# A new order for the front of an eight-core attention, gated delta rule and MLP kernel

### What does this kernel compute?

```python
h = rms_norm(x, norm_mix_w)
z = h @ w_in                     # aq, ak, av | dq, dk, dv | beta, decay | dz | gates
y_att = sliding_window_sink_attention(aq, ak, av, sinks)
dq, dk, dv = split(silu(causal_short_conv(dqkv, conv_w)))
dq, dk = l2_normalize(dq), l2_normalize(dk)          # 8 heads of 128
o = gated_delta_rule(dq, dk, dv, g, beta)            # chunks: L = beta k k^T decay, solve (I + L), scan over chunks
y_dn = rms(o) * dn_norm_w * silu(dz)
merged = g_att * (y_att @ w_branch_attn) + g_dn * (y_dn @ w_branch_delta)
x = x + merged @ w_out
x = x + square(relu(rms_norm(x, norm_mlp_w) @ w_mlp_up)) @ w_mlp_down
out = rms_norm(x, final_norm_w)
```

### Which lines change?

The lists of PE, ACT, DVE, POOL and SP are put into another order in the stretch ahead of the scan; the arithmetic stays. On POOL the decay weights are scaled first and the two multiplications of `own` move behind the third and fourth weight split. On PE the decay projection and sums come earlier, the grams use two bank pairs in turn, the key sums go to bank 2, and dz's slots come before gd's; the last two gd slots stand between `z32` and `uw32`. The attention transposes and the product move to the end of this stretch and into the scan. On ACT each `hi` stands ahead of the `tap0` that it followed, the decay exponentials and the copies of the key sums and of `aq` come earlier, the copy of `ga` later relative to the value blocks, and one table is loaded by hand. On DVE the scores of pairs 2 and 3 come before conv(9), the substitution is mixed with the blocks 10 to 14, and conv(15) and the softmax follow the two transposes. In the scan, one slot of bra moves behind the second state update. In `GROW` the place `arg` joins at slot 30 instead of 25. The diff, cut to its core, in the order GROW, POOL, PE, ACT, DVE (indentation reduced):

```diff
-GROW = [(23, (("late_ring", 0), ("raw", 0))),
-        (25, (("arg", 0),)),
+GROW = [(19, (("late_ring", 0), ("raw", 0))),
         (28, (("vtmp", 0),)),
         (29, (("dinv", 0),)),
-        (31, (("x", 0), ("v", 0), ("tt", 0))),
+        (30, (("arg", 0),)),
+        (32, (("x", 0), ("v", 0), ("tt", 0))),
         (37, (("x", 2 * D), ("v", 2 * D), ("k", 2 * D), ("tt", 2 * D)))]
 ADDED = [place for _, places in GROW for place in places]
...
-lo(0)
...
 pool.tensor_tensor(wbd, wbd, cols(par["mix"], KT, B32), ALU.mult).then_inc(wbd_ok, 1)
+lo(0)
 lo(1)
+lo(2)
...
 pool.tensor_tensor(own, xt[:, :, S - P:S], cols(par["mix"], KT), ALU.mult).then_inc(own_ok, 1)
+lo(3)
...
 pool.tensor_tensor(own, own, rstd_b[:, S - P:S].unsqueeze(1).to_broadcast([P, KT, P]), ALU.mult).then_inc(own_ok, 1)
-for b in range(2, N_KV):
+for b in range(4, N_KV):
...
-kv_block(0, range(4, 6))
 pe.wait_ge(wbd_ok, 1)
...
-kv_block(0, range(6, KT))
-kv_block(1, range(0, 4))
+kv_block(0, range(4, 6))
...
-kv_block(1, range(4, KT))
-kv_block(2, range(0, 4))
+kv_block(0, range(6, KT))
+kv_block(1, range(0, 3))
...
-kv_block(2, range(4, KT))
+kv_block(1, range(3, KT))
+kv_block(2)
 kv_block(3)
...
-    if p:
-        pe.wait_ge(l_ok, p)
+    if p == 1:
+        pe.wait_ge(gexp_ok, 5)
+        pe.wait_ge(sp_dve, 2)
+    if p >= 2:
+        pe.wait_ge(l_ok, p - 1)
...
-            m = pe.matmul(heads(4)[:, 4 * hh + t, :], kT[:, 2 * p + hh, tok], kT[:, 2 * p + hh, tok],
+            m = pe.matmul(heads(4 + 2 * (p % 2))[:, 4 * hh + t, :], kT[:, 2 * p + hh, tok], kT[:, 2 * p + hh, tok],
...
 pe.wait_ge(sq_ok, 1)
 key_square_rows(0)
+kv_block(5)
+key_square_cols(0)
+grams(0)
 own_slot("aq", 1)
-kv_block(5)
-pe.wait_ge(sp_dve, 2)
-key_square_cols(0)
+kv_block(6)
+key_pairs_t()
 own_slot("aq", 2)
-kv_block(6)
 own_slot("aq", 3)
-pe.wait_ge(kat_ok, 2)
...
+grams(1)
 kv_block(7)
+pe.wait_ge(acc_a, ACCS.index("aq") + 1)
+queries_t()
+grams(2)
 own_slot("ga", 0)
-grams(0)
+kv_block(8)
 own_slot("ga", 1)
...
-kv_block(8)
 pe.wait_ge(qat_ok, 1)
 key_square_rows(1)
-grams(1)
+grams(3)
+kv_block(9, range(0, 4))
+key_square_cols(1)
+kv_block(9, range(4, KT))
 own_slot("ga", 2)
-key_square_cols(1)
-kv_block(9)
-grams(2)
+kv_block(10)
+value_rows(0)
 own_slot("ga", 3)
-value_rows(0)
-kv_block(10)
-grams(3)
-own_slot("gd", 0)
+kv_block(11)
 value_rows(1)
-kv_block(11)
-own_slot("gd", 1)
+scores()
+own_slot("dz", 0)
+kv_block(12)
 value_rows(2)
-scores()
-kv_block(12)
-own_slot("gd", 2)
+own_slot("dz", 1)
...
-own_slot("dz", 3)
+own_slot("gd", 1)
...
 pe.wait_ge(xd_ok, 2)
 pe.wait_ge(scm_ok, 1)
 z32(0)
-pe.wait_ge(gexp_ok, 5)
...
 value_rows(7)
-pe.wait_ge(acc_a, ACCS.index("dz") + 1)
+own_slot("gd", 2)
+pe.wait_ge(conv_ok, N_KV)
 uw32(0)
+own_slot("gd", 3)
 pe.wait_ge(z_ok, 4)
-pe.wait_ge(pn_ok, 1)
...
-pe.wait_ge(vt_ok, NH)
 uw32(1)
-pe.wait_ge(pt_ok, 1)
 query_slot(0)
 z64(0)
 z64(1)
-pe.wait_ge(wb_ok, 2)
...
 z64(2)
 z64(3)
-pe.wait_ge(ya_ok, 1)
 u64(0)
 u64(1)
 query_slot(2)
+u64(2)
+u64(3)
 pe.wait_ge(z6_ok, NB)
 key_rows(0)
-u64(2)
-u64(3)
 query_slot(3)
-pe.wait_ge(u6_ok, 2)
+pe.wait_ge(u6_ok, NB)
 key_rows(1)
-pe.wait_ge(u6_ok, NB)
+pe.wait_ge(pn_ok, 1)
+for a in range(8):
+    m = pe.transpose(heads(2)[:, a, :], pr[:, a, :], ident)
+m.then_inc(pt_mm, 1)
+pe.wait_ge(tk_ok, 1)
...
 pe.wait_ge(acc_a, ACCS.index("dq_b") + 1)
 new_values(0)
-pe.wait_ge(tk_ok, 2)
+pe.wait_ge(pt_ok, 1)
...
+m.then_inc(pv_mm, 1)
+state_update(0)
+pe.wait_ge(tk_ok, 3)
+keys_state(1)
+pe.wait_ge(ya_ok, 1)
+folded("bra", folded_t(yt), 1, 0)
+new_values(1)
 for h in range(NH):
     m = pe.transpose(heads(2)[:, h, :], zq[:, P * h:P * h + P], ident)
 m.then_inc(qtr_mm, 1)
-pe.wait_ge(tk_ok, 3)
-folded("bra", folded_t(yt), 1, 0)
-state_update(0)
-keys_state(1)
+state_update(1)
 folded("bra", folded_t(yt), 1, 1)
-new_values(1)
-state_update(1)
-folded("bra", folded_t(yt), 1, 2)
 keys_state(2)
 new_values(2)
+folded("bra", folded_t(yt), 1, 2)
...
-hi(3)
-silu(0)
...
 act.dma_start(scr_g, g_rows).then_inc(g_out, 16)
+act.activation(e_g, ps[:, 6, 0:32], ACT.Exp).then_inc(gexp_ok, 1)
...
+hi(3)
 tap0(1)
+silu(0)
+silu(1)
 hi(4)
-silu(1)
+tap0(2)
...
 square(4)
-tap0(5)
-hi(7)
-silu(5)
 act.wait_ge(ksr_mm, 1)
 act.activation(ks_rows, ps[:, 2, :], ACT.Copy).then_inc(ksr_ok, 1)
+hi(7)
+tap0(5)
+for t in range(NB):
+    decay(t)
+silu(5)
 square(5)
...
-decay(0)
-decay(1)
+hi(8)
 tap0(6)
-hi(8)
-decay(2)
-decay(3)
+act.wait_ge(kat_mm, 1)
+act.activation(k_t2, ps[:, 2, 0:256], ACT.Copy).then_inc(kat_ok, 1)
+copy_acc("aq", zaq)
 silu(6)
 square(6)
-copy_acc("aq", zaq)
-act.wait_ge(kat_mm, 1)
-act.activation(k_t2, ps[:, 2, 0:256], ACT.Copy).then_inc(kat_ok, 1)
+diagonals(0)
+hi(9)
 tap0(7)
-hi(9)
...
-diagonals(0)
+diagonals(1)
+hi(10)
 tap0(8)
-hi(10)
...
-diagonals(1)
+hi(11)
+tap0(9)
 act.wait_ge(sc_dve, 4)
+act.preload_act_table_set("natural_log_exp_and_others")
 act.activation(ss, ss_e, ACT.Ln).then_inc(rs_ok, 1)
 act.wait_ge(rs_ok, 1)
 act.activation(ss, ss, ACT.Exp, scale=-0.5).then_inc(rs_ok, 1)
-tap0(9)
-hi(11)
+diagonals(2)
+diagonals(3)
 silu(9)
-diagonals(2)
+hi(12)
+tap0(10)
 value_out(0)
-tap0(10)
-hi(12)
+silu(10)
+hi(13)
+tap0(11)
 copy_acc("ga", ga)
 value_out(1)
-silu(10)
-diagonals(3)
-tap0(11)
-hi(13)
+silu(11)
+hi(14)
+tap0(12)
...
-hi(15)
-copy_acc("gd", gd)
...
 tap0(14)
-value_out(5)
 silu(14)
-act.wait_ge(pe_ok, 2)
-act.activation(pr, pr, ACT.Exp).then_inc(exp_ok, 1)
-act.activation(es, es, ACT.Exp).then_inc(exp_ok, 1)
-tap0(15)
-silu(15)
 act.wait_ge(own_mm, done("dz"))
 act.activation(dz, ps[:, ACC_BANK["dz"], :], ACT.Silu).then_inc(acc_a, 1)
+value_out(5)
 act.wait_ge(kv_mm, N_KV)
 act.dma_start(at, scr_g[24:32, C:P].unsqueeze(0).to_broadcast([P, NH, C])).then_inc(e_own_in, 16)
+tap0(15)
 value_out(6)
+silu(15)
...
 z_copies(0)
+z_copies(1)
 value_out(7)
-z_copies(1)
 uw_copies(0)
-act.wait_ge(pt_mm, 1)
-act.activation(pt, heads(6), ACT.Copy).then_inc(pt_ok, 1)
+copy_acc("gd", gd)
 uw_copies(1)
 z6_copy(0)
 z6_copy(1)
-act.wait_ge(pv_mm, 1)
...
+act.wait_ge(pe_ok, 2)
+act.activation(pr, pr, ACT.Exp).then_inc(exp_ok, 1)
+act.activation(es, es, ACT.Exp).then_inc(exp_ok, 1)
 u6_copy(0)
...
-conv(6)
+conv(4)
 differences(2)
 differences(3)
+conv(5)
 key_scales(0)
+scores_l(0)
+conv(6)
+scores_l(1)
 conv(7)
-scores_l(0)
 conv(8)
-scores_l(1)
 key_scales(1)
+scores_l(2)
+scores_l(3)
 dve.wait_ge(gexp_ok, 5)
 dve.wait_ge(sc_dve, 6)
 dve.tensor_tensor(acol, s_col, e_g, ALU.mult).then_inc(vcol_ok, 1)
+conv(9)
 dve.wait_ge(rs_ok, 2)
 dve.tensor_tensor(vcol, beta, ss, ALU.mult).then_inc(vcol_ok, 1)
-conv(9)
-scores_l(2)
-conv(10)
-scores_l(3)
...
-for j in range(0, 3):
+for j in range(0, 2):
     substitute(j)
-for n in range(4):
-    norm(11 + n)
-    substitute(3 + 6 * n)
-    taps(11 + n)
-    for j in range(4 + 6 * n, 9 + 6 * n):
+for n in range(5):
+    norm(10 + n)
+    substitute(2 + 6 * n)
+    taps(10 + n)
+    if n == 2:
+        dve.wait_ge(sc_mm, 1)
+        dve.scalar_tensor_tensor(out=pr, in0=heads(4), scalar=HD ** -0.5, in1=mat("key_mask"), op0=ALU.mult,
+                                 op1=ALU.add).then_inc(scm_ok, 1)
+    for j in range(3 + 6 * n, min(8 + 6 * n, B32 - 1)):
         substitute(j)
-for j in range(27, B32 - 1):
-    substitute(j)
-dve.wait_ge(sc_mm, 1)
-dve.scalar_tensor_tensor(out=pr, in0=heads(4), scalar=HD ** -0.5, in1=mat("key_mask"), op0=ALU.mult,
-                         op1=ALU.add).then_inc(scm_ok, 1)
+dve.wait_ge(sub_b, B32 - 1)
+dve.transpose(xt_diag.rearrange("p q i -> p i q"), x_blk).then_inc(xd_ok, 1)
+dve.transpose(x_diag.rearrange("p q j -> p j q"), x_blk.rearrange("p i j -> p j i")).then_inc(xd_ok, 1)
+conv(15)
 dve.wait_ge(scm_ok, 1)
 dve.tensor_reduce(mx, pr, AX_X, ALU.max).then_inc(mx_ok, 1)
 dve.wait_ge(mx_ok, 1)
```

151 lines of the change are left out of this document (73 added, 78 removed).

### What did one profiled run look like?

One profiled execution on the slowest core, in us unless ns is written; L12 is line 12 of the kernel. 1 busy time (PEld: TensorE's weight loads), 2 busy tenths in 40 slices (PEclk: granted clock), 3 DMA queues, 4 the chain that ended last, 5 costly groups with the idle time before them and its releaser, 6 DMA issues.

```text
span 373.4 us, 4577 instructions; the slowest of 8 cores (364.2 to 373.4 us)
## 1 busy us (share of the span) xinstructions
PE 312.6 (84%) x1866; PEld 182.5 (49%) x1866; DVE 152.4 (41%) x304; ACT 120.6 (32%) x213; POOL 61.4 (16%) x36
## 2 busy tenths in 40 slices
PE   0759889949599998998955899999959789999963
PEld 0126667525447776664614656767843223333310
DVE  0851436271743456999788000366850110100001
ACT  2802535272534665333433612324520000010001
POOL 1545222220221122222055500000100000000000
PEclk9989999969969999999985589999996899999999
DMA  7990589833422564346355708073999999999980
GB/s 209 333 310 2 219 305 305 286 127 112 169 86 84 226 225 164 120 169 207 133 181 141 271 2 337 25 313 126 308 328 345 341 348 348 350 341 352 326 314 31
DMA packets 14790, 83.28 MB, mean 223 GB/s; under 512 B 2576, under 2 KB 2864, under 8 KB 6448
## 3 DMA queue, kind: packets, MB, share of 16 engines
q1 hardware_dynamic: 12672, 79.96, 61.3%
q10 hardware_dynamic: 2096, 3.01, 2.9%
...
## 4 chain that ended last, share of the span: by engine, by line
PE 53%; DVE 22%; DMA 14%; ACT 7%; issue 2%; ACTq 1%; SPq 0%; DVEq 0%
PE ps L444 19%; PE ps L401 12%; DMA arena<-w_own 9%; DVE arena L1169 5%; PE ps L456 5%; DMA arena<-x_t 3%; DVE arena L1266 2%; DVE arena L1269 2%; PE ps L513 2%; ACT arena L848 2%; DMA scr_g<-arena 2%; PE ps L722 2%; DVE ps L1158 1%; PE ps L712 1%; DVE h_lo L1152 1%
## 5 line engine op out<-in xcount | busy, mean ns | idle before, releaser
L444 PE MATMUL ps<-arena 128*64 128x512 f32 x376 | 91.0, 617 | 11.5 <-ACT arena L840 7.2
L357 POOL TENSOR_TENSOR w_lo<-arena,w_hi 128x1024 fp32r<-128x1024 f32 x16 | 38.6, 2414 | 120.1 <-ACT w_hi L836 120.1
L401 PE MATMUL ps<-h_hi,w_hi 128*128 128x512 f32 x128 | 52.8, 412 | 4.7 <-DVE arena L1169 3.0
L444 PEld LDWEIGHTS ps<-arena 128*64 128x64 f32 x376 | 25.5, 140 | 60.6 <-issue 44.4
L401 PE MATMUL ps<-h_lo,w_hi 128*128 128x512 f32 x128 | 50.3, 393 | 0.0
L401 PE MATMUL ps<-h_hi,w_lo 128*128 128x512 f32 x128 | 50.3, 393 | 0.0
L1169 DVE SCALAR_TENSOR_TENSOR arena<-ps,arena 128x511 f32<-128x511 f32 (+2 forms) x48 | 35.9, 749 | 19.8 <-ACT arena L848 18.6
L401 PEld LDWEIGHTS ps<-h_hi,w_hi 128*128 128x128 f32 x128 | 24.3, 190 | 16.7 <-issue 7.3
L401 PEld LDWEIGHTS ps<-h_hi,w_lo 128*128 128x128 f32 x128 | 24.3, 190 | 5.4
L401 PEld LDWEIGHTS ps<-h_lo,w_hi 128*128 128x128 f32 x128 | 24.4, 191 | 4.8 <-issue 0.2
L848 ACT ACTIVATE arena<-ps,arena 128x512 f32<-128x512 f32 x16 | 10.9, 684 | 43.2 <-DVE ps L1158 43.2
...
## 6 DMA issues: line engine op xcount, KB each, us to landing
...
```

Source lines behind the costliest of these rows:

```text
L357: pool.tensor_tensor(w_lo[:, b % RK, :], raw[:, b % RK, :], w_hi[:, b % RK, :].bitcast(F32), ALU.subtract).then_inc(w_ok, 1)
L401: m = pe.matmul(out_ap, lhs[a], rhs[b], start=first and n == 0, stop=last and n == 2)
L444: m = pe.matmul(ps[64 * half:64 * half + 64, ACC_BANK[name], :], lhs(k), w[:, kk, 512 * half:512 * half + 512], start=k == 0, stop=k == to ...
```

### What were the times without the change?

| what | value |
|---|---|
| device time, median of 3 runs | 376.89 us (376.01 to 377.35) |
| the profiled execution | 375.18 us |
| its span on the slowest core (core 2) | 373.4 us |
| spans of the eight cores | 364.2 to 373.4 us |
| PE busy | 312.6 us (84%) |
| DVE, ACT, POOL busy | 152.4, 120.6, 61.4 us |
| bytes moved on the core | 83.28 MB, mean 223 GB/s |

### What happened to the run time?

Change in run time: -6.4%.

The changed kernel's profiled execution took **353.49 us** (span 351.7 on core 2, the slowest, and 1.8 around it), against 375.18 before; another run took 352.87. The ratio of the times, against four runs of the kernel before with a median of 377.12, is **0.9364, with a 95% interval of 0.9308 to 0.9419**: 6.4% faster. The forecast was 346, range 337 to 358. So the time lies inside the range, but 7.5 us above the forecast and outside the forecast's own 341 to 351; it is the widening for the rivals that takes it in. (The median of all four runs after is 363.69, because in two of them the cores of a die ran at a lower granted clock; such runs are left out of every ratio here.)

The account below looks back on a forecast made before the run. Bound: a full weight stream released by the second state update, with TensorE's queue and its holes ahead. Scan 25.7 us earlier (5.4 + 21.3 + 8.6 + 1.0 - 10.6), release 26.6, one slot less 3.1: 375.2 - 29.7 = 345.5, forecast 346, range 337 to 358.

Parts of the forecast that it names:

- What bounds it: Whole kernel: a full weight stream sets the end, the second state update's release its start, TensorE's in-order queue the time before.
- The slot less in the stream: Behind the release: "arg" joins at slot 30 instead of 25, so 33 slots remain instead of 34, -3.1 us.
- the product in the scan: The attention product moves from the merging groups into the scan: 1.0 us off before the scan, 1.0 added within it.
- The holes of the middle: TensorE between kv block 4 and the scan: waits of 9.0, 7.2 and 5.1 go, -21.3 us, and half-clock time, -8.6.
- the sentence on the broadcasts: Start of the kernel: decay broadcasts landing late only push DVE's differences into time it waits for kv block 4 anyway.
- Start to kv block 4: From the start to kv block 4: reordered POOL work and earlier decay sums start that block 5.4 us earlier, at 53.2.
- The new wait: At the first dz slot: PE waits 7.3 us for the "ga" copy; with 2.3 restart and 1.0 value-copy wait, +10.6.
- Slots among the merging groups: Around the 32-row groups: gd slots 2 and 3 fill the copies' time, their work only moves; attention product leaves, -1.0 us.
- (b): Rival: clock stays at the 1.2 GHz level in the 32-row groups, +9, 355 us; chance 0.15.
- (a): Rival: dz slot 0 waits only 3.5 us, PE stays warm, later steps gain 2; 8 less, 338 us; chance 0.17.
- (c): Rival: after the dz slot 0 wait the clock doesn't come back, 36.8 us of work takes twice as long; 382; chance 0.04.
- (d): Rival: the weight stream itself, not its release, is the limit, so an earlier front only waits; 375 us; chance 0.04.

Follow-up runs that it names:

- sums_late: Kernel after with the decay sums put back behind the first half of kv block 2; its ratio could not be told apart from the kernel after's.
- ga_copy_early: Kernel after with ScalarE's copy of "ga" right behind the first value copy, ahead of silu(10), hi(13) and tap0(11); ratio 0.941 to the kernel before.
- beside_taps: Kernel after with POOL's splits of kv blocks 12 to 15 made to start with VectorE's taps; wait at the first dz slot 4.3 us, 7.4 in the kernel after.
- no_split: Kernel after with POOL splitting only 8 of 1024 columns of kv blocks 12 to 15; wait at the first dz slot 4.2 us, 7.4 in the kernel after.

### Why was the prediction right, and where it was wrong?

**What bounds it: right.** The end hangs on the release by the second state update and a full stream behind it: 106.7 us where 107 was forecast, and 13.4 from the scan's start to the release, as forecast. The slot less in the stream and the product in the scan came as priced, by their sum.

**The holes of the middle: right, but for one cover.** The 9.0 ahead of the 32-row groups and the waits for "aq" are gone. Of the 5.1 for the key squares 2.1 stayed on core 2 and 4.6 on core 7. The step that failed is the sentence on the broadcasts, "if they land late, DVE's differences slide into a time in which it waits for kv block 4 anyway": they landed 16.4 us after issue beside 2 MB of own slots. TensorE was through kv block 4 at 60.9 on core 2, but VectorE came to norm(4) only at 66.0, because differences 0 and 1 stand ahead of it: it waited 3.2 us for the second broadcast, and one difference was held by a split. The key squares need norm(4). The moved DMAs were priced by when they go out, not by what moves beside them.

**Start to kv block 4: size off.** Forecast 5.4, with kv block 4 at 53.2; measured 55.2. The last square's wait went further than taken (4.6 to 0.6, forecast 2.5 left), but 3.5 came new ahead of the decay sums, with half clock behind it. The rule of the held operation, priced with care for the substitution, was not carried to the two small operations that the same move of POOL's work put beside a split; and sums_late showed that the early sums earned nothing as they stand.

**The new wait: right in size and cause.** 7.4 against 7.3 (136.0 less 128.6 is 7.4 by the prediction's own figures). The walk along VectorE was late by about 4 at both ends (substitution from 126.6, forecast 121.9; dz slot 0 at 139.8, forecast 136.0), as TensorE was, so the difference came out right though neither end did. That moving the copy only moves the wait, ga_copy_early added.

**Slots among the merging groups: the step that cost most on core 2.** The prediction said that "their work only moves". On core 1 it does: first 32-row group at 176.7, scan at 212.8, 2.7 ahead of the forecast. On core 2 that stretch is 8.2 longer (44.4 against 36.1 by the timeline): a hole of 3.6 with loads full beside it, half clock behind it, and half clock behind the wait of 1.8 for silu(15). That wait the sum had at nothing: conv(15) moved behind the transposes to clear the 9.0, and what needs it, value rows 7, stands right behind the first 32-row group. (The forecast's 1.0 is for value copies ahead of the groups, and measured 0.8.) The hole it left as it was: in the kernel before it was 1.2 on core 2, among the "waits under 1.3". The sum by core 2, with the scan's start from the chain of waits: 2.6 late at the groups and 5.8 in the stretch up to the scan (44.6, forecast 38.8) make the 8.4 by which the scan came late.

**Luck.** Core 1's 344.3, so near the forecast, is not the sum come true. There dz slot 0 came 2.6 late (138.6), the way from it to the 32-row groups was 2.6 shorter than forecast (38.1 for 40.7), the stretch to the scan 2.7 shorter, and the stream behind the release 1.3 longer (108.3). That the slowest core's 353.5 lies in the range is owed to the range of (b), whose 355 it nearly meets, while the way there was another.

**Rivals.** (b) came true in part, by another way than it was put: the clock stood at 0.50 in 195 to 200, not because the groups run cold but behind a hole, and where the hole was taken away the query slot ran at the full clock. (a), (c) and (d) did not come; beside_taps and no_split put (a)'s short wait at 4.2 to 4.3.

What stays open: that the hole is a wait for instructions is shown by the packets' times and by its going when the loads are held. Why the packet comes late on some cores beside full DMA and in time on others (core 1), no run tells.
